# PSUM banks in three pools, a one-instruction absolute value, and a recurrence with four difference buffers and a head norm in pieces

**Profile.** The page is one execution under the profiler, slowest core; times in us unless marked ns, Lnnn a source line. Parts: engine busy times, 40 slices in busy tenths (PEclk is TensorE's granted clock), DMA queues, the critical chain, the costliest instruction groups (busy, mean ns, idle before and its releaser), DMA issues.

```text
span 1962.9 us, 18798 instructions
## 1 busy us (share of the span) xinstructions
PE 1613.7 (82%) x7544; PEld 1076.3 (55%) x7544; DVE 755.9 (39%) x1191; ACT 335.5 (17%) x555; POOL 265.2 (14%) x286
## 2 busy tenths in 40 slices
PE   6997999988988797784799989976968777787873
PEld 4685888766867433331588857866843233332331
DVE  6898655444263311113522258576231000100003
ACT  3301000124002010001201157532100000000001
POOL 0102003200000311102100014553020000000001
PEclk9998999999989799897799967988979999999996
DMA  4221223210417799996112100101779999999993
GB/s 181 74 86 65 86 86 104 68 65 1 150 65 314 262 424 423 425 423 263 71 65 86 65 1 0 44 1 44 287 276 422 427 426 427 427 427 427 428 413 154
DMA packets 53315, 416.21 MB, mean 212 GB/s; under 512 B 11872, under 2 KB 13152, under 8 KB 24944
## 3 DMA queue, kind: packets, MB, share of 16 engines
q1 hardware_dynamic: 43504, 398.22, 50.5%
q0 software_dynamic: 9728, 16.81, 2.3%
HBM read 402.37 MB, written 29.39 MB: 220 GB/s over the span
## 4 chain that ended last, share of the span: by engine, by line
PE 51%; DMA 28%; DVE 11%; ACT 4%; POOL 3%; issue 2%; SPq 0%; POOLq 0%; DVEq 0%; ACTq 0%
PE bank L1217 31%; PE bank L547 7%; DMA arena<-in_expert_down 7%; DMA arena<-in_expert_up 6%; DMA arena<-in_expert_gate 5%; DMA ring<-in_expert_in 5%; PE bank L557 3%; DMA arena<-in_expert_in 2%; DVE arena L1861 1%; PE bank L1471 1%; DMA ring<-in_stream_a 1%; DVE top L1860 1%; DVE ring_low L1756 1%; PE bank L1330 1%; PE bank L1439 1%
## 5 line engine op out<-in xcount | busy, mean ns | idle before, releaser
L547 PE MATMUL bank<-arena 128*64 128x512 f32 x960 | 286.1, 654 | 76.5 <-DMA arena<-in_expert_gate 19.8
L547 PEld LDWEIGHTS bank<-arena 128*64 128x64 f32 x960 | 95.8, 151 | 250.7 <-issue 248.3
L547 PE MATMUL bank<-ring,arena 128*64 128x512 f32 x576 | 187.3, 640 | 24.8 <-DMA ring<-in_expert_gate 10.1
L714 DVE TENSOR_TENSOR arena<-misc,bank 128x256 f32<-128x256 f32 (+1 forms) x32 | 17.7, 554 | 450.7 <-PE bank L547 307.9
L1755 DVE CAST ring_high<-ring 128x2048 fp32r<-128x2048 f32 x60 | 76.4, 1274 | 292.2 <-DMA ring<-in_stream_a 169.9
L1756 DVE TENSOR_TENSOR ring_low<-ring,ring_high 128x2048 fp32r<-128x2048 f32 x60 | 140.8, 2346 | 2.1
L557 PE MATMUL bank<-arena 128*64 128x512 f32 x480 | 123.2, 603 | 22.0 <-issue 9.8
L1217 PE MATMUL bank<-ring_low,xn_high 128*128 128x512 f32 x288 | 113.7, 395 | 0.0
L1217 PE MATMUL bank<-ring_high,xn_low 128*128 128x512 f32 x288 | 113.0, 392 | 0.0
L1217 PE MATMUL bank<-ring_high,xn_high 128*128 128x512 f32 x288 | 112.9, 392 | 0.0
L547 PEld LDWEIGHTS bank<-ring,arena 128*64 128x64 f32 x576 | 61.4, 147 | 91.2 <-issue 91.2
(11 more groups left out here) (354 smaller groups left out, 2969.0 us busy)
## 6 DMA issues: line engine op xcount, KB each, us to landing
ring<-in_stream_a SPq DMA_DIRECT2D x42, 1024.0 KB, 5.0
arena<-in_expert_in SPq DMA_DIRECT2D x20, 2048.0 KB, 33.8
arena<-in_expert_gate SPq DMA_DIRECT2D x20, 2048.0 KB, 28.7
arena<-in_expert_up SPq DMA_DIRECT2D x20, 2048.0 KB, 28.2
arena<-in_expert_down SPq DMA_DIRECT2D x20, 2048.0 KB, 29.0
ring<-in_expert_in SPq DMA_DIRECT2D x12, 2048.0 KB, 33.6
ring<-in_expert_up SPq DMA_DIRECT2D x12, 2048.0 KB, 31.6
ring<-in_expert_down SPq DMA_DIRECT2D x12, 2048.0 KB, 30.4
```

Of the source, the lines that this page charges most:

```text
L547: last = nc.tensor.matmul(h[side * SLOTS:(side + 1) * SLOTS, :], tokens[:, k, side * SLOTS:(side + 1) * SLOTS], w[:, k * 512:(k + 1) * 512 ...
```

**Old kernel.**

| what | before |
|---|---|
| time, median of 3 runs | 1964.2 us (1962.18 to 1970.22) |
| profiled execution: its own time | 1964.63 us |
| profiled execution: span | 1962.9 us |
| busy in the span: PE, DVE, ACT, POOL | 1613.7, 755.9, 335.5, 265.2 us |
| stick-breaking | about 1141 to 1266.4 us of the span |
| recurrence, to the transposes of its result | about 1266.4 to 1358.5 us |
| stretch 1222 to 1236 (stick-breaking): PE, DVE busy; clock | 14.00, 8.65 of 14.00 us; 0.73 |
| stretch 1292.5 to 1315.9 (one head of the recurrence): PE, DVE, POOL busy; clock | 15.67, 15.94, 13.10 of 23.40 us; 0.78 |

**Reference program.**

```python
def stick_breaking_attention(q, k, v):           # 8 heads of 64
    ...
        z = jnp.einsum('bhtd,bhsd->bhts', q[:, :, t0:t1], k[:, :, :t1]).astype(jnp.float32) * scale
        ...
        log_beta = jax.nn.log_sigmoid(z)
        log_keep = jnp.where(valid, jax.nn.log_sigmoid(-z), 0.0)
        log_tail = lax.cumsum(log_keep, axis=3, reverse=True) - log_keep
        w = jnp.where(valid, jnp.exp(log_beta + log_tail), 0.0)
        outs.append(jnp.einsum('bhts,bhsd->bhtd', w.astype(v.dtype), v[:, :, :t1]))

def hgrn2_chunked(q, k, v, log_f):               # 4 heads of 128, chunks of 128
    ...
        bc = jnp.cumsum(gc, axis=2)
        diff = bc[:, :, :, None, :] - bc[:, :, None, :, :]
        decay = jnp.exp(jnp.where(causal, diff, -jnp.inf))
        scores = jnp.einsum('bhtd,bhsd,bhtsd->bhts', qc, kc, decay)
        o = jnp.einsum('bhts,bhsv->bhtv', scores, vc) + jnp.einsum('bhtd,bhdv->bhtv', qc * jnp.exp(bc), state)
        b_last = bc[:, :, -1, :]
        state = jnp.exp(b_last)[..., None] * state + jnp.einsum(
            'bhsd,bhsv->bhdv', kc * jnp.exp(b_last[:, :, None, :] - bc), vc)

# then, per head: o = rmsnorm(o, gain); the recurrent heads are also multiplied by silu(gate)
```

**Change tried.** Stick-breaking: the Z units take turns in banks 0 to 2, the R units in banks 3 to 6, SO has bank 7. VectorE takes the absolute value of Z as max(-z, z) in one scalar_tensor_tensor in place of a bitwise and. Recurrence: diff has four buffers of one head's width, POOL runs up to four levels ahead of VectorE's products and ScalarE's exponentials two levels ahead; VectorE reads the scores of a level two levels after its products, not one. The head's exponentials (kd, qexp) are spread over levels 3 to 5, HO of the head before comes after level 2, not 1, and POOL's square, root, scale and gate of a head stand at four places.

```diff
--- before.py
+++ after.py
@@ -91,15 +91,20 @@
 
 
     def __init__(self):
-        self.index, self.reader = {}, []
-
-    def add(self, key, reader):
+        self.index, self.reader, self.place, self.turn = {}, [], [], {}
+
+    def add(self, key, reader, banks=tuple(range(BANKS))):
+
+
         assert key not in self.index, key
+        turn = self.turn.get(banks, 0)
+        self.turn[banks] = turn + 1
         self.index[key] = len(self.reader)
         self.reader.append(reader)
+        self.place.append(banks[turn % len(banks)])
 
     def bank(self, key):
-        return self.index[key] % BANKS
+        return self.place[self.index[key]]
 
     def filled(self, key):
         return self.index[key] + 1
@@ -112,9 +117,12 @@
 
     def read_before(self, key):
 
-        old = self.index[key] - BANKS
-        if old < 0:
+
+        i = self.index[key]
+        earlier = [n for n in range(i) if self.place[n] == self.place[i]]
+        if not earlier:
             return None, 0
+        old = earlier[-1]
         who = self.reader[old]
         return who, self.reader[:old + 1].count(who)
 
@@ -234,12 +242,12 @@
     for h in range(SBH + 3):
         if h < SBH:
             for s in range(NT2):
-                u.add(("Z", h, s), "dve")
+                u.add(("Z", h, s), "dve", (0, 1, 2))
         if 2 <= h < SBH + 2:
             for s in range(NT2):
-                u.add(("R", h - 2, s), "dve")
+                u.add(("R", h - 2, s), "dve", (3, 4, 5, 6))
         if h >= 3:
-            u.add(("SO", h - 3), "act")
+            u.add(("SO", h - 3), "act", (7,))
     for h in range(HGH):
         for lv in range(LEVELS):
             if lv == 0:
@@ -248,7 +256,7 @@
             u.add(("L", h, lv), "dve")
             if lv == 2:
                 u.add(("KV", h), "dve")
-            if lv == 1 and h >= 1:
+            if lv == 2 and h >= 1:
                 u.add(("HO", h - 1), "act")
     u.add(("HO", HGH - 1), "act")
     for k in range(KC):
@@ -1038,7 +1046,9 @@
         sp_low = part("sp_low", ring_place[1], 0, [2, STICK])
         sums_left = part("sums_left", misc_place, 2816, [2, P])
 
-        diff = at(arena, 0, [2, SEQ]); qE = at(arena, 1024, [2, SEQ]); kE = at(arena, 2048, [2, SEQ])
+        diff = [at(arena, 0, [SEQ]), at(arena, SEQ, [SEQ]), at(x_flat, 3072, [SEQ]), at(x_flat, 3072 + SEQ, [SEQ])]
+        DIFFS = len(diff)
+        qE = at(arena, 1024, [2, SEQ]); kE = at(arena, 2048, [2, SEQ])
         hsc = at(arena, 3072, [2, SEQ]); qexp = at(arena, 4096, [2, SEQ])
         kd = at(x_flat, 0, [2, SEQ]); kdR = at(x_flat, 1024, [2, SEQ])
         states = at(x_flat, 2048, [2, NT, P])
@@ -1673,16 +1683,20 @@
 
             def level_exp(n):
                 act.wait_ge(diff_ready, n + 1)
-                v = diff[:, n % 2, :] if n % LEVELS < LEVELS - 1 else diff[:, n % 2, 1:SEQ:2]
+                v = diff[n % DIFFS] if n % LEVELS < LEVELS - 1 else diff[n % DIFFS][:, 1:SEQ:2]
                 A.activation(v, v, ACT.Exp).then_inc(diff_exp, 1)
 
-            def head_exps(h):
+            def chunk_exps(h, chunks):
+
+                for t in chunks:
+                    ins = A.activation(kd[:, h % 2, t * P:(t + 1) * P], bc[:, h, t * P:(t + 1) * P], ACT.Exp,
+                                       bias=bc[:, h, (t + 1) * P - 1:(t + 1) * P], scale=-1.0)
+                if t == NT - 1:
+                    ins.then_inc(kd_exp, 1)
+
+            def query_exp(h):
                 if h >= 2:
                     act.wait_ge(psum_filled2, U2.filled(("HO", h - 2)))
-                for t in range(NT):
-                    ins = A.activation(kd[:, h % 2, t * P:(t + 1) * P], bc[:, h, t * P:(t + 1) * P], ACT.Exp,
-                                       bias=bc[:, h, (t + 1) * P - 1:(t + 1) * P], scale=-1.0)
-                ins.then_inc(kd_exp, 1)
                 A.activation(qexp[:, h % 2, :], bc[:, h, P:L2], ACT.Exp).then_inc(q_exp, 1)
 
             def head_copy(h):
@@ -1690,20 +1704,24 @@
                 read2(A.copy(mixed[:, :, 512 + h * HD:512 + (h + 1) * HD],
                              b[:, :].rearrange("p (t d) -> p t d", d=HD)))
 
-            head_exps(0)
+            chunk_exps(0, range(NT))
             level_exp(0)
+            query_exp(0)
+            level_exp(1)
             for h in range(HGH):
                 for lv in range(LEVELS):
                     n = h * LEVELS + lv
-                    if lv == LEVELS - 1 and h + 1 < HGH:
-                        head_exps(h + 1)
-                    if n + 1 < HGH * LEVELS:
-                        level_exp(n + 1)
+                    if n + 2 < HGH * LEVELS:
+                        level_exp(n + 2)
                     if lv == 0:
                         b = unit2(("KT", h))
                         read2(A.copy(kdR[:, h % 2, :], b[:, :]))
-                    if lv == 1 and h >= 1:
+                    if lv == 2 and h >= 1:
                         head_copy(h - 1)
+                    if lv == 3 and h + 1 < HGH:
+                        query_exp(h + 1)
+                    if lv in (4, 5) and h + 1 < HGH:
+                        chunk_exps(h + 1, range(2 * lv - 8, 2 * lv - 6))
             head_copy(HGH - 1)
             for k in range(KC):
                 b = unit2(("mT", k))
@@ -2039,7 +2057,7 @@
                     wait_read2(dve, ("Z", h, NT2 - 1))
                     if h >= 2:
                         dve.wait_ge(sp_low_ready, h - 1)
-                    V.tensor_scalar(v.bitcast(U32), z.bitcast(U32), 0x7FFFFFFF, None, ALU.bitwise_and).then_inc(z_ready, 1)
+                    V.scalar_tensor_tensor(v, z, -1.0, z, ALU.mult, ALU.max).then_inc(z_ready, 1)
                 if h >= 2:
                     g = h - 2
                     for s in range(NT2):
@@ -2066,7 +2084,7 @@
                 h, lv = divmod(n, LEVELS)
                 half = P >> (lv + 1)
                 dve.wait_ge(diff_exp, n + 1)
-                e = halves(diff[:, n % 2, :], half)
+                e = halves(diff[n % DIFFS], half)
                 ins = V.tensor_tensor(halves(qE[:, n % 2, :], half)[:, :, 1, :], e[:, :, 1, :],
                                       halves(hq[:, h, :], half)[:, :, 1, :], ALU.mult)
                 if lv == LEVELS - 1:
@@ -2116,9 +2134,11 @@
             dve.wait_ge(keys_ready, 1)
             head_products(0)
             for n in range(HGH * LEVELS):
+                if n >= 2:
+                    dve.wait_ge(psum_filled2, U2.filled(("L", (n - 2) // LEVELS, (n - 2) % LEVELS)))
                 level_products(n)
-                if n >= 1:
-                    level_read(n - 1)
+                if n >= 2:
+                    level_read(n - 2)
                 if n % LEVELS == LEVELS - 1 and n // LEVELS + 1 < HGH:
                     head_products(n // LEVELS + 1)
 
@@ -2129,6 +2149,7 @@
                     dve.wait_ge(squared, SBH + g + 1)
                     V.tensor_reduce(rstd[:, 32 + 4 * g:36 + 4 * g], out_squares, AX.X, ALU.add)\
                         .then_inc(squares_ready, 1)
+            level_read(HGH * LEVELS - 2)
             level_read(HGH * LEVELS - 1)
 
             g = HGH - 1
@@ -2247,14 +2268,34 @@
             def level_diff(n):
                 h, lv = divmod(n, LEVELS)
                 half = P >> (lv + 1)
-                src, dst = halves(bc[:, h, P:L2], half), halves(diff[:, n % 2, :], half)
-                if n >= 2:
-                    pool.wait_ge(level_ready, n - 1)
+                src, dst = halves(bc[:, h, P:L2], half), halves(diff[n % DIFFS], half)
+                if n >= DIFFS:
+                    pool.wait_ge(level_ready, n - DIFFS + 1)
                 ref = src[:, :, 0, half - 1:half].broadcast_to([P, SEQ // (2 * half), half])
                 ins = G.tensor_tensor(dst[:, :, 1, :], src[:, :, 1, :], ref, ALU.subtract)
                 if lv < LEVELS - 1:
                     ins = G.tensor_tensor(dst[:, :, 0, :], ref, src[:, :, 0, :], ALU.subtract)
                 ins.then_inc(diff_ready, 1)
+
+            def head_rows(g):
+                return mixed[:, :, 512 + g * HD:512 + (g + 1) * HD], rstd[:, 32 + 4 * g:36 + 4 * g]
+
+            def out_square(g):
+                wait_read2(pool, ("HO", g))
+                v, _ = head_rows(g)
+                G.tensor_tensor(out_squares, v, v, ALU.mult).then_inc(squared, 1)
+
+            def out_root(g):
+                pool.wait_ge(squares_ready, SBH + g + 1)
+                then(root_of(head_rows(g)[1], HD))
+
+            def out_scale(g):
+                v, root = head_rows(g)
+                then(G.tensor_tensor(v, v, root[:, :, None].broadcast_to([P, NT, HD]), ALU.mult))
+
+            def out_gate(g):
+                v, _ = head_rows(g)
+                G.tensor_tensor(v, v, hgate[:, :, g * HD:(g + 1) * HD], ALU.mult).then_inc(heads_normed, 1)
 
             pool.wait_ge(psum_filled2, U2.filled(("SO", SBH - 1)))
             pool.wait_ge(carried, HGH * NT2)
@@ -2265,17 +2306,16 @@
                     head_square(SBH - 1)
```

(21 more changed lines are left out.)

**After the run.** Slower: a run takes 0.71% more time than it did.

The changed kernel took 1978.7 us (median of 7 runs, 1975.56 to 1983.72) against 1964.07 us (median of 7) for the kernel before: ratio 1.0071, 95% interval 1.0055 to 1.0088, some 14 us slower. The profiled execution has a span of 1976.6 us against 1962.9 us.

What follows compares the result with a forecast made beforehand. Waits as work passes from engine to engine, not busy shares, were taken to bound both stages. Stick-breaking at about +1 us and the recurrence at -10 us gave -9 us together: 1955.5 us, range 1945 to 1967.

Steps and rivals of the forecast that it cites:

- The new absolute value is faster, about -4 us: Stick-breaking, early steps: the two-source form takes 2.01 us against 2.79 for the bitwise one, only some on the path; -4 us.
- The pools tie TensorE to VectorE's read of Z, about +5 us in the early steps: Stick-breaking, steps 2 to 4: fourth Z unit waits for VectorE's read, early R work moves behind it; +5 us.
- The forecast of +1 us for the stage: Stick-breaking sum: about -4 us from the absolute value and +5 us from the pools, later almost nothing.
- The recurrence gains 10 us: Recurrence: -6 us norm waits, -4 us exponential waits, -1 us TensorE waits, +1 us POOL and VectorE overlap; -10 us.
- four buffers and a norm in four pieces remove VectorE's 3 us waits: Recurrence: VectorE no longer stands 2.96 us while POOL does a whole head norm; -6 us.
- The strongest other way: Stick-breaking: Z tie in every step, TensorE at lower clock; +20 us against -7, so 1977 us; chance of slower 0.14.

**Why the prediction was wrong.**

The main cause of the measured 14 us: in stick-breaking VectorE's absolute value takes longer in its new form, 2.02 us in place of 1.09, and it still stands until POOL's 4 us instruction for the low part ends whenever POOL has begun first. The eight absolute values took 20.7 us before and 31.0 us after. That is 10.3 us, beside a stage that is 12.3 us longer; the chain of work that ended last runs through this instruction in heads 0 to 3, 5 and 7. Of the 10.3 us, 7.4 are the longer instruction itself (2.02 against 1.09 us, eight times), and 2.9 are more standing (14.8 against 11.9 us).

That the standing is on the path is shown: holding POOL's instruction back until the absolute value had ended, and changing nothing else, brought all eight to 2.0 us, the stage from 138.1 to 127.2 us, and the ratio from 1.0071 to 1.0010. But this took away all 14.8 us of standing, of which 11.9 were there before the change; it makes up for the loss and does not divide it. The division comes from undoing the two parts. With the bitwise form back and the pools kept the stage took 135.5 us, with the banks going round again and the new form kept 134.0, with both undone 124.4. Undoing one of the two gives back little; only both together give back the loss.

- **"The new absolute value is faster, about -4 us": wrong, and in its sign.** This is the step that failed. I compared means: 2.79 us for the bitwise form, 2.01 us for a two-source instruction of the same size. But 2.79 was a mean of two durations of 1.09 us, one of 1.53, and three of 4.2 to 4.6 us in which the instruction stood behind POOL's. Alone, the bitwise form is the faster one by 0.93 us, and the two-source form stands behind POOL too (4.91 to 5.78 us in four heads, 4.00 in the last). The chain of waits of the kernel before had a 1.10 beside the 4.24; two durations for one size should have been asked about before their mean was used.
- **"The pools tie TensorE to VectorE's read of Z, about +5 us in the early steps": the tie is there, but most of its price was paid elsewhere.** TensorE stood 5.41, 8.17 and 3.45 us at the fourth Z unit. With only the low part held back it stood as long (17.2 against 17.9 us in the stage), and yet the stage was short. On the path the tie itself cost little: in head 3 the absolute value started 4.75 us after the start of the sum before it and not 4.50. But POOL's instruction started at 4.63 us in both, so 0.25 us of delay turned the order round and became 3.76 us of standing. The order follows the pools and not the form: with the bitwise form and the pools the absolute value of head 3 took 4.85 us, with the two-source form and no pools 2.03 us. That is one part of the price: with the bitwise form the pools made the stage 4.6 us longer up to the start of the last absolute value. The other part, 6.4 us, came behind that, where TensorE's granted clock was 0.82 and not 1.00. The two-source form without the pools cost 4.7 and 4.9 us in the same two parts, with a clock of 0.89, and both together 10.8 and 2.9 us, with a clock of 0.97. The forecast of +1 us for the stage had none of this. Why the clock at the end of the stage fell in one kernel and not in the other stays open.
- **"The recurrence gains 10 us": wrong, it gained 0.2 us.** The step that failed was that four buffers and a norm in four pieces remove VectorE's 3 us waits. The pieces still stand in POOL's one order of work. At level 4 POOL came to the square of the output of the head before, the first piece of its norm, and stood there 6.50 and 6.29 us, until TensorE had done that head's output and ScalarE had copied it; the differences of levels 5 and 6 stood behind it, so the lead of four buffers was used up once per head. In all POOL waited 18.0 us for these copies, against 11.0 us before; in exchange its 11.3 us of waiting for free buffers were gone. The root stood in the same way before the next head's first difference, for the sum of the squares. With the square two levels later, and what depends on it moved along, POOL waited 4.9 us for the copies (and 11.0 us, not 7.2, for the sums of the squares), the recurrence fell from 91.6 to 81.6 us and the ratio from 1.0071 to 1.0025: the forecast gain was really there, and was lost to where the square stood.
- **ScalarE's order of work, which the prediction does not name, was not what cost the gain.** With ScalarE's exponentials for the keys of the next head brought ahead of its exponential for the level, the 3.12 us of waiting at the head's product were gone, but the recurrence stayed at 92.2 us: the wait went on to the next level exponentials, which POOL feeds.
- **The strongest other way was named with a wrong mechanism.** I gave 1977 us for a Z tie that recurs in every step and holds TensorE at its lower clock, at +20 us in stick-breaking, with 7 us gained elsewhere. The time was near, 1978.7 us, and that is luck: the stage lost 12 us and not 20, nothing was gained elsewhere, and the mean granted clock of the stage was 0.76 against 0.78 before, with 3.1 us more of TensorE's busy time (114.1 against 111.0). What held the path in the early heads was VectorE, in a longer instruction and behind POOL.
- **A slip in the sum.** 9 us below 1964.2 is 1955.2 us, and not 1955.5; nothing hangs on it.

Open: with the pools and the absolute value undone and only the recurrence changed, the kernel took 1972.8 us against 1965.6 us, a ratio of 1.0031 (1.0011 to 1.0052), with stages no longer than before in its profile. So up to 6 of the 14 us may have a cause outside the two stages that these runs do not show. In the profiles of all seven changed kernels the stretch up to stick-breaking, whose code is the same, took 0.6 to 8.7 us longer than in the one profile of the kernel before; whether that is chance is not shown. For the same reason the ratios do not rank the kernels as the stages do (1.0010 with the low part held back at 127.2 us of stick-breaking, 1.0031 with both parts undone at 124.4), and the account above rests on the stages. Holding the low part back in the kernel before, which had 11.9 us of the same standing, was not tried. Nor was the square placed later together with the low part held back; if the two added up, the estimate from the runs would be 14 us lost, less 9 and 12, some 7 us below the kernel before.

**What to carry to other kernels.**

When one line's instructions of one size show two durations, look for what runs on the neighbouring engine before comparing means: here VectorE's 1.09 us became 4.2 us where POOL had started first. Where a race on a path is decided by a tenth of a microsecond, try an explicit order; here it took one wait and gave back 12 us. When two parts of a change are undone one by one and the costs do not add up, split the stage: here they added up as far as VectorE set the pace, and not at the end, where TensorE's clock differed. More buffers lengthen an engine's lead only up to the first instruction in its own order that waits for somebody else; place such an instruction behind the work that feeds the path.

**What the runs showed of the hardware that I had not expected.**

VectorE's absolute value and POOL's low part exclude each other for whole instructions, in both orders: an absolute value of 1.09 us that came 0.13 us first made POOL's 3.96 us instruction take 4.81, and one of 2.02 us that came 0.12 us later took 5.78. It holds for the bitwise form with one SBUF input (1.09 us for 1792 columns alone, 4.23 behind POOL) as for the form that reads two (2.02 and 4.91). The Trainium skill, "VectorE: DVE Perf Modes", section "Mode 2×_2P — use both read ports for one tensor", explains why one input can take both ports, for two results a cycle. The trace agrees: 1792 columns in 1.09 us with one input, and in 2.02 us with two.
